# Front-end norm in halves, on a slot table between the K/V blocks of an attention-and-convolution layer

## What was changed

f1 and f3 take an optional half, of 8 of the 16 k-slices each; a half f3 marks a resource of its own, on which `front_b` waits by slice. The list of old steps becomes a table by block, with several steps at some blocks, none at blocks 10 and 19, and all four K/V blocks of the last own tile behind the last new-path block (before, two of them were). `front_b` of the context moves from block 3 to block 5, and f3 of the context from block 2 to block 3; f1 of the first own tile moves from block 10 to 8 and 9, its f3 from 12 to 12 and 13, and its `front_b` from 13 to 14.

```diff
-            P.dma("sync", "xh" if tile == "halo" else "x0", xb, tile_src(tile, N), writes=[xres])
+            P.dma("sync", "xh" if tile == "halo" else "x0", xb, tile_src(tile, N),
+                  writes=[xres, (xres, "h", 0), (xres, "h", 1)])
...
-            def f1():
-                P.op("scalar", lambda e: e.activation(out=hap, in_=xb, func=AF.Square),
-                     reads=[xres], writes=hres)
+            def f1(hf=None):
+                k0, k1 = (0, KC) if hf is None else (hf * 8, hf * 8 + 8)
+                P.op("scalar", lambda e: e.activation(out=hap[:, k0:k1, :], in_=xb[:, k0:k1, :], func=AF.Square),
+                     reads=[xres], writes=hres[k0:k1])
...
-            def f3():
+            def f3(hf=None):
+                k0, k1 = (0, KC) if hf is None else (hf * 8, hf * 8 + 8)
                 P.op("vector", lambda e: e.tensor_tensor(
-                    out=xb, in0=xb, in1=rstd_bc[:, 0:N].unsqueeze(1).broadcast_to([128, KC, N]), op=ALU.mult),
-                    reads=[xres, "rstd_bc"], writes=[xres])
+                    out=xb[:, k0:k1, :], in0=xb[:, k0:k1, :],
+                    in1=rstd_bc[:, 0:N].unsqueeze(1).broadcast_to([128, k1 - k0, N]), op=ALU.mult),
+                    reads=[xres, "rstd_bc"], writes=[(xres, "h", hf)] if hf is not None else [xres])
...
-                        reads=[xres, "gm", ("m", 7)], writes=[("hT", hname, kc)])
+                        reads=[xres, (xres, "h", kc // 8), "gm", ("m", 7)], writes=[("hT", hname, kc)])
...
-        old_steps = (fa[0] + [lambda: front_b(0)] + fa[1] + [lambda: front_b(1)] + kb[0] +
-                     fa[2] + [lambda: front_b(2)] + kb[2][0:3] + [fa[3][0], kb[2][3], fa[3][1], fa[3][2],
-                                                                  lambda: front_b(3)] + kb[3])
+        F1, F2, F3 = 0, 1, 2
+        CTXI, HALO, OWN0, OWN1 = 0, 1, 2, 3
+        sched = {
+            0: [fa[CTXI][F1]],
+            1: [fa[HALO][F1]],
+            2: [fa[CTXI][F2]],
+            3: [fa[CTXI][F3], fa[HALO][F2]],
+            4: [fa[HALO][F3]],
+            5: [lambda: front_b(CTXI)],
+            6: [lambda: front_b(HALO)],
+            7: [kb[CTXI][0]],
+            8: [kb[CTXI][1], lambda: fa[OWN0][F1](0)],
+            9: [lambda: fa[OWN0][F1](1)],
+            11: [fa[OWN0][F2]],
+            12: [lambda: fa[OWN0][F3](0)],
+            13: [lambda: fa[OWN0][F3](1)],
+            14: [lambda: front_b(OWN0)],
+            15: [kb[OWN0][0]],
+            16: [kb[OWN0][1]],
+            17: [kb[OWN0][2], lambda: fa[OWN1][F1](0)],
+            18: [kb[OWN0][3], lambda: fa[OWN1][F1](1)],
+            20: [fa[OWN1][F2]],
+            21: [lambda: fa[OWN1][F3](0)],
+            22: [lambda: fa[OWN1][F3](1)],
+            23: [lambda: front_b(OWN1)],
+        }
+        old_steps = []
+        for slot in range(24):
+            steps = sched.get(slot, [])
+            old_steps.append(lambda steps=steps: [s() for s in steps])
+        old_steps += kb[OWN1]
         run_newpath(old_steps)
```

## The computation

```python
h_ctx = rms_norm(ctx, norm_g) * (1.0 + scale_c) + shift_c
qc, kc, vc, ... = split_proj(h_ctx @ w_in); kc = rms_norm(kc, k_norm_g)
h = rms_norm(x, norm_g) * (1.0 + scale) + shift        # 4096 x 2048
q, k, v, ga, b, cg, hh, gc = split_proj(h @ w_in)
q, k = rope(rms_norm(q, q_norm_g)), rope(rms_norm(k, k_norm_g))
attn = silu(ga) * latent_attention(q, k, v, kc, vc)    # keys: 256 context + 4096 latent
conv = silu(gc) * (b * short_conv(cg * hh, conv_w))
x = x + gate * (concat([attn, conv]) @ w_out)
return rms_norm(x, final_norm_g)
```

## The kernel as it stood

| | |
|---|---|
| measured, two runs | 1277.33 and 1422.41 us |
| the profiled execution: its own time | 1277.7 us |
| its span, slowest core (7) | 1276.1 us |
| spans of all cores | 1262.4 to 1276.1 us |
| busy: PE, ACT, DVE, POOL | 76%, 38%, 31%, 20% |
| granted TensorE clock, mean | 0.938 of full speed |

### Its profile

The page is one execution under the profiler, slowest core; times in us unless marked ns, Lnnn a source line. Parts: engine busy times, 40 slices in busy tenths (PEclk is TensorE's granted clock), DMA queues, the critical chain, the costliest instruction groups (busy, mean ns, idle before and its releaser), DMA issues.

```text
span 1276.1 us, 17082 instructions; the slowest of 8 cores (1262.4 to 1276.1 us)
## 1 busy us (share of the span) xinstructions
PE 970.8 (76%) x5604; PEld 465.9 (37%) x5604; DVE 396.2 (31%) x721; ACT 487.0 (38%) x876; POOL 257.3 (20%) x260
## 2 busy tenths in 40 slices
PE   0111274687973886999999998978989989879995
PEld 0111152343431333444444443433433434344442
DVE  0000133227361464002222222334444444432232
ACT  0000142254541342110000001878888889850121
POOL 1001033237564343001111111010000000001322
PEclk9999887788887998999999999989999999979998
DMA  9999948347604444588877740870000000021342
GB/s 154 152 151 153 158 68 183 79 74 170 122 1 58 74 68 67 78 119 118 113 102 99 100 67 8 137 121 1 1 2 1 1 1 2 1 100 66 132 152 113
DMA packets 101030, 107.31 MB, mean 84 GB/s; under 512 B 4176, under 2 KB 94672, under 8 KB 98768
## 3 DMA queue, kind: packets, MB, share of 16 engines
q0 software_dynamic: 80640, 73.44, 40.9%
q1 hardware_dynamic: 20304, 32.78, 8.6%
HBM read 171.26 MB, written 8.39 MB: 141 GB/s over the span
## 4 chain that ended last, share of the span: by engine, by line
PE 62%; DMA 23%; issue 4%; DVE 4%; ACT 4%; POOL 2%; POOLq 0%; DVEq 0%; ACTq 0%
PE PS L762 17%; DMA big<-xT 10%; PE PS L920 9%; DMA R<-w_mod 8%; PE PS L882 8%; PE PS L837 8%; PE PS L736 4%; PE PS L861 4%; PE PS L465 4%; DMA R<-w_out 4%; PE PS L654 2%; DMA R<-w_in 1%; PE PS L457 1%; PE PS L588 1%; DVE work L851 1%
## 5 line engine op out<-in xcount | busy, mean ns | idle before, releaser
L873 ACT ACTIVATE work<-PS 128x1024 bf16<-128x1024 f32 x272 | 277.3, 1022 | 31.5 <-DVE work L887 14.4
L762 PE MATMUL PS<-R 128*128 128x512 bf16 x1024 | 223.4, 379 | 0.0
L887 DVE TENSOR_TENSOR work<-work 128x512 bf16<-128x512 bf16 x272 | 127.8, 474 | 168.8 <-ACT work L873 154.3
L882 PE MATMUL PS<-work,V 128*128 128x512 bf16 x544 | 163.8, 383 | 8.7 <-DVE work L848 4.4
L837 PE MATMUL PS<-big,KT 128*128 128x512 bf16 x544 | 163.9, 384 | 0.2 <-ACT work L776 0.2
L762 PEld LDWEIGHTS PS<-R 128*128 128x128 bf16 x1024 | 99.0, 98 | 117.3
L861 PE MATMUL PS<-work,ones_bf 128*128 128x512 bf16 x272 | 104.2, 383 | 27.9 <-DVE work L887 27.8
L920 PE MATMUL PS<-R,big 128*128 128x512 bf16 x512 | 111.7, 381 | 0.0
L346 PE MATMUL PS<-s_bf,R 128*128 128x2 bf16 x512 | 14.8, 165 | 116.5 <-DMA R<-w_mod 116.5
L465 PE MATMUL PS<-R,big 128*128 128x512 bf16 x384 | 96.2, 408 | 0.0
L588 PE MATMUL PS<-big 128*128 128x128 bf16 x384 | 31.8, 249 | 71.2 <-DMA big<-xT 48.1
(11 more groups left out here) (112 smaller groups left out, 926.7 us busy)
## 6 DMA issues: line engine op xcount, KB each, us to landing
R<-w_mod POOLq DMA_DIRECT2D x8, 2048.0 KB, 25.5
R<-w_conv POOLq DMA_DIRECT2D x8, 2048.0 KB, 19.0
big<-xT POOLq DMA_DIRECT2D x6, 2048.0 KB, 30.2
R<-w_in POOLq DMA_DIRECT2D x5, 2048.0 KB, 18.1
big<-xT SPq DMA_DIRECT2D x2, 4096.0 KB, 29.0
wg<-w_mod POOLq DMA_DIRECT2D x8, 1024.0 KB, 20.9
R<-w_out POOLq DMA_DIRECT2D x4, 2048.0 KB, 15.2
big<-xown SPq DMA_DIRECT2D x8, 1024.0 KB, 4.9
```

What stands on the lines that cost most here:

```text
L762: P.op("tensor", lambda e, wb4=wb4, kc=kc, g=g, tt=tt, b=b: e.matmul(bank(b), wb4[:, kc, g, :], hT_own[:, kc, tt * 512:(tt + 1) * 512], st ...
L873: P.op("scalar", lambda e, sp=sp, pp=pp: e.activation(out=PT[pp], in_=PS[sp][:], func=AF.Exp, scale=sm_scale), reads=[psr(sp * 2), psr(sp ...
L882: P.op("tensor", lambda e, ob=ob, chunk=chunk, g=g, pp=pp, cl=cl: e.matmul(bank(ob), V[:, chunk, g * 128:(g + 1) * 128], PT[pp][:, cl * 51 ...
L887: P.op("vector", lambda e, pp=pp, tq=tq: e.tensor_tensor(out=tmpb[tq], in0=PT[pp][:, 0:512], in1=PT[pp][:, 512:1024], op=ALU.add), reads=[ ...
```

## Expected

The prediction took loads of x, not TensorE, to bound the stage between 159 and 400 us; -19 - 2 + 3 + 3 = -15 us of 1277 gave 1262 us, range 1247 to 1275 us.

## Measured

The changed kernel takes 1273.68 us (median of 26 runs), the kernel before 1281.37 us (median of 25). By the ratio that is 0.53%, or 6.8 us, faster. The profiled execution took 1271.5 us, and its slowest core, now core 2, spans 1270.0 us. The first x tile is used at 156.2 us there and at 159.5 us in the trace before, so that absolute times of the two traces stand 3.3 us apart from the start.

A forecast was written before the change was run, and what follows sets the result against it.

The forecast's parts named there:

- the stage is paced by its loads: Between 159 and 400 us the stage is paced by its loads of x and not by TensorE.
- tile 2 would gain 19 us: Tile 2's load, mostly alone on the DMA engines, lands near 215 instead of 234.5 us: about 19 us gained.
- this load be issued 4 us sooner: The context's f3 (4.4 us of VectorE) leaves block 3's front, so tile 2's load is issued near 191, not 195.1 us.
- the first own load would cost tile 3 3 us: The first own tile's load now overlaps tile 3's load: +3 us.
- f3 in halves yields 2 us at its first place: Halving f3 can remove both TensorE idle times of 8.25 us, yet yields only 2 us at the first one.
- The floor of 34 us for a tile: 13.3 us from first gram to next load's issue plus 20.6 us to landing: a tile takes at least about 34 us.
- the second own load would cost tile 5 3 us: The second own tile's load overlaps tile 5's load more than before: +3 us.
- the end of the stage would come out even: At the end the 8.25 us are repaid, as the last front_b and four K/V blocks stand behind block 23: 0.

## Looking back

### Why the prediction was too large

The prediction was 1262 us, 15 us faster: -19 us because tile 2's load is freed of the first own tile's, -2 us for f3 in halves, +3 us because the first own tile's load then overlaps tile 3's, +3 us because the second own tile's load overlaps tile 5's more, and 0 for the end of the stage. The direction was right; the gain was less than half as large.

**The main cause.** The change is two changes of opposite sign. Placing the steps of the context and the halo as in the change, which moves the context's front_b from block 3 to block 5, takes the first own tile's load out of tile 2's way; by itself that gives a ratio of 0.9893 to the kernel before (-13.7 us of 1281). All the rest, f1 and f3 in halves and the own tiles' steps at new blocks, by itself gives 1.0057 (+7.3 us). Together they measure 0.9947, -6.8 us. The prediction had -19 + 3 = -16 us for the first part and -2 + 3 + 0 = +1 us for the second, so that most of what was missing lies in the second. By the traces that part loses above all because the first own tile's front_b, which issues the second own tile's load, moved from block 13 to block 14, while tile 5's load is issued behind block 15: two loads of 512 tokens of x that were issued 12.9 us apart are now 6.5 us apart, and the one that TensorE waits for is used 27.9 us after its issue instead of 21.1.

The six programs that have both loads fall into two groups by that one place (medians of the eight cores, us):

| front_b of the first own tile | kernel | second own load ahead of tile 5's by | tile 5: issue to first use |
|---|---|---|---|
| block 13 | before | 12.9 | 21.1 |
| block 13 | before, with only the context's and the halo's steps moved | 12.9 | 20.7 |
| block 13 | changed, with this front_b one block sooner | 14.0 | 21.1 |
| block 14 | changed | 6.5 | 27.9 |
| block 14 | changed, with the context's and the halo's steps moved back | 6.6 | 27.3 |
| block 14 | changed, with the second own tile's last steps moved back | 7.6 | 29.4 |

In the changed kernel without the second own load at all it is 20.6 us, and the ratio to the kernel before 0.9877.

**That the stage is paced by its loads: right at tiles 2 and 5.** With the context's and the halo's steps moved alone, TensorE kept both its waits of 8.25 us behind a whole f3 and the kernel was still 1.07% faster; and with the second own load taken out of the changed kernel the wait before tile 5 was gone.

**That tile 2 would gain 19 us: right in kind, too large.** It gained 12.5 us. The trace read was that of the slowest core, and its crowded load of 39.4 us was also the slowest of the eight; from issue to first use the median core needs 34.2 us before and 23.5 us after. And the context's f3, which was expected to leave the way and let this load be issued 4 us sooner, brought only 1.9 us (35.4 to 33.5 us from the first use of x). It now runs beside the rope of block 3 on GpSimd, behind which the load is issued. Timeline of the changed kernel, VectorE and GpSimd (start us, us, engine, line):

```profile
177.98 0.72 POOL L985 TENSOR_TENSOR work<-work,wg 128x256 f32<-128x256 f32 x1 [1.01 <-DVE KT L517]
...
183.13 4.41 DVE L405 TENSOR_TENSOR big<-big,work 128x4096 f32<-128x4096 f32 x1
183.22 4.91 POOL L985 TENSOR_TENSOR work<-work,wg 128x256 f32<-128x256 f32 x1 [2.30 <-DVE KT L517]
```

The same rope instruction takes 0.72 us alone and 4.91 us when the multiply has started 0.09 us earlier: it finishes only after the multiply has.

**That the first own load would cost tile 3 3 us: wrong, it cost nothing.** The gain is 12.5 us at tile 2 and 12.7 us at tile 3. This error and the one before it have opposite signs and partly cancel, which is luck.

**That f3 in halves yields 2 us at its first place: about right, but at a price.** The gain grew from 12.7 to 18.8 us at tile 4, but 3.6 us of these 6.1 are a K/V block of the first own tile that now stands behind tile 4's first use instead of ahead of it. What is left is 2.5 us, and TensorE's idle time between the two uses fell by as much, from 8.2 to 5.6 us. It took front_b's later block as well: with front_b one block sooner and the halves as changed, TensorE was idle for 9.8 us there, more than before, since VectorE then works on the second half (4.41 us) and on front_b's share (4.89 us on the slowest core) in one go. The floor of 34 us for a tile does not hold: without that block the median core went from tile 3 to tile 4 in 31.5 us.

**That the second own load would cost tile 5 3 us: the failed step.** From tile 4 to tile 5 the gain fell from 18.8 to 9.4 us. The K/V block that was put off takes 3.6 us of that; 5.8 us are added waiting, about twice the term. Beside the same kernel without the second own load, which goes from tile 4's first use to tile 5's in 34.6 us instead of 42.6, the collision costs 8.0 us. The prediction saw the overlap and sized it too low, because it did not compare how far apart the two loads are issued. In the changed kernel tile 5's load is issued 15.6 us earlier, counted from the first use of x (152.1 to 136.5), but the other load only 9.2 us earlier (139.2 to 130.0), since its front_b stands a block later. On the slowest core of each trace tile 5 lands 34.1 us after the issue of the second own load before (305.1 to 339.2) and 37.9 us after it in the changed kernel (289.1 to 327.0): tile 5's load, brought nearer to its neighbour, does not land nearer to it. The Trainium skill, "DMA: Bandwidth & Descriptors", section "Issuing engines are not separate DMA queues", says that transfers started by SyncE and by GpSimd run on the same 16 DMA engines and interleave; the trace agrees, by the 31.4 us beside 21.0 us for the same load.

**That the end of the stage would come out even: it lost 2.7 us** (9.4 to 6.7). With the second own tile's last steps moved back, that stretch took 59.5 us instead of 61.9, though that kernel was not faster (0.9962). TensorE's clock has a part in it that stays open. After the wait of 11 us before tile 5, the granted clock from 327.2 to 330.0 us was 0.50 of full speed, the lower of its two levels; the gram at 327.25 us took 1.86 us and the projection behind it 5.17 us, the first line here (TensorE timeline of the changed kernel):

```profile
328.91 5.17 PE L469 MATMUL PS<-R,big 128*128 128x512 bf16 x16
...
334.02 1.06 PE L592 MATMUL PS<-big 128*128 128x128 bf16 x16
334.92 3.62 PE L469 MATMUL PS<-R,big 128*128 128x512 bf16 x16
```

The next pair took 1.06 and 3.62 us, 2.4 us less in all, at the full clock. But neither this slow start nor the long end takes the 2.4 us by itself. With the old end put back, TensorE waited 7 to 11 us before tile 5 (5 to 11 in the changed kernel) and started at 0.50 too on the slowest core, and the stretch took 59.5 us; with the changed end and hardly a wait before tile 5 (front_b one block sooner) it took 60.1 us. How the 7 us that the second part loses divide between the collision and this end is not settled by the kernels' times: moving front_b back alone measured 0.9921 against 0.9947, with overlapping intervals.

By the medians of the eight cores the sum is then -12.5 - 0.2 - 2.5 + 5.8 + 2.7 = -6.7 us (tile 2, tile 3, f3 in halves, tile 5, end), where the prediction had -19 + 3 - 2 + 3 + 0 = -15.

### What to carry to other kernels

Where a step in the schedule issues a load, moving the step moves the load: write down the issue times of all loads before and after, and the distance between the one that is waited for and its neighbours, before pricing anything on the compute engines. Test a change of several parts by its parts: here one part alone was better than the whole, and the other alone was slower than the kernel before. Take the size of a wait from the median of the cores, since the slowest core may be slow in just that wait. And when two kernels are compared from one point to another, count the work that stands between the points in each: a block that was put off looks like a gain.

### What the runs showed of the hardware

A VectorE multiply of two SBUF operands held up a GpSimd multiply that started just behind it until it was done: 4.91 us instead of 0.72 beside a half f3 of 4.41 us, and, before the change, 9.05 us beside a whole one of 8.68 us. Beside the half instruction the hold was about half as long. Timeline of the kernel before:

```profile
358.51 8.68 DVE L402 TENSOR_TENSOR big<-big,work 128x8192 f32<-128x8192 f32 x1
358.72 9.05 POOL L953 TENSOR_TENSOR work<-work,wg 128x256 f32<-128x256 f32 x1 [2.60 <-DVE KT L513]
```

The Trainium skill, "SBUF — State Buffer", section "Who interferes with whom", says that a VectorE instruction with two SBUF inputs contends with a GpSimd instruction that reads SBUF, and calls the contention for their shared ports an exclusive lock. The trace agrees, with these durations. What matters is what stands behind the blocked instruction: in the changed kernel, behind the one of 4.91 us, it is the issue of tile 2's load on GpSimd's stream.
